# A ten-row router, contiguous gate/up weight reads, a VectorE turn of the SwiGLU row and a later last residual in a two-layer mixture of experts

### What is the reference?

```python
coarse = softmax(t @ wg + bg)                     # 4 groups
grp = argmax(coarse); p_grp = coarse[grp]
fine = (t @ we + be).reshape(T, 4, 8)[:, grp]     # the 8 experts of that group
top_p, top_i = top_k(softmax(fine), 2)
w = p_grp * top_p / sum(top_p)
for e in range(32):                               # w_gu 1024 x 1024, w_down 512 x 1024
    a, u = split(t @ w_gu[e], 2)
    out += gate[e] * ((silu(a) * u) @ w_down[e])
```

### What was edited?

The two logit rows of a token, 4 group and 32 expert logits, are laid out as five rows of eight (the group row padded with a very low value), ten rows for the two token blocks. First and second maximum are found in all ten rows at once, and the group is chosen afterwards. The rank matrices and the membership table become bfloat16. The busiest-expert count goes to another bank. The gate/up weights of a lane become a contiguous run of columns instead of every fourth one; VectorE's 32x32 transpose, fed with every fourth column of the SwiGLU row, brings the result into the layout that down needs, in place of TensorE's transpose and a copy. Only two of the first four gathers precede the first gate/up product; the other two stand in its middle, and the last residual product behind it.

```diff
-LG = G4 + NE
+LG = E8 + NE
+GROWS = 1 + G4
...
-        before = sb("before", [P, P])
-        ones = sb("ones", [P, P])
+        before = sb("before", [P, P], BF16)
+        ones = sb("ones", [P, P], BF16)
+        member = sb("member", [P, TB, NE], BF16)
...
-                        cw = w[:, kk, :].rearrange("p (a f q) -> p a q f", a=2, q=LANES)
+                        cw = w[:, kk, :].rearrange("p (a q f) -> p a q f", a=2, q=LANES)
...
-            def turn(es, gd, count, gates_count):
+            def turn(es, ss, gd, gates_count):
                 pe.wait_ge(es.gates_built, gates_count)
-                pe.wait_ge(es.act_done, count)
-                tr(PS[:, B_TR, 0:P], HH, ident[:])
                 for t in range(TB):
-                    last = tr(PS[:, B_TR, (1 + t) * P:(2 + t) * P], gd[:, t], ident[:])
+                    last = tr(PS[:, B_TR, t * P:(t + 1) * P], gd[:, t], ident[:])
...
-                pe.wait_ge(es.turned_taken, count * 2 - 1)
+                pe.wait_ge(ss.act_done, count)
...
-                mm(PS[:, B_GU, 0:NE], before[:], member[:, 0, :], start=True, stop=True)
-                mm(PS[:, B_GU, NE:2 * NE], ones[:], member[:, 0, :], start=True, stop=False)
-                mm(PS[:, B_GU, NE:2 * NE], before[:], member[:, 1, :], start=False, stop=True)
-                mm(PS[:, B_GU, 2 * NE:3 * NE], ones[:], member[:, 0, :], start=True, stop=False)
-                mm(PS[:, B_GU, 2 * NE:3 * NE], ones[:], member[:, 1, :], start=False, stop=True).then_inc(ranks_psum, 1)
-                residual(1, 1)
+                mm(PS[:, B_GU, 0:2 * NE], before[:], member[:, :, :], start=True, stop=True)
+                mm(PS[:, B_GU, NE:2 * NE], ones[:], member[:, 0, :], start=False, stop=True,
+                   skip_group_check=True).then_inc(ranks_psum, 1)
+                for t in range(TB):
+                    last = mm(PS[:, B_TR, 0:NE], ones[:], member[:, t, :], start=(t == 0), stop=(t == TB - 1),
+                              skip_group_check=True)
+                last.then_inc(ranks_psum, 1)
                 pe.wait_ge(rows_scaled, TB * (l + 1))
-                for q, bank in enumerate((B_XG, B_Y, B_TR, B_XG)):
+                def first_chunks(q):
                     if q == 3:
                         pe.wait_ge(es.gather_taken, 1)
-                    gather(es, 0, 0, q, bank, group_is_first=True)
+                    gather(es, 0, 0, q, (B_XG, B_Y, B_TR, B_XG)[q], group_is_first=True)
+                first_chunks(0)
+                first_chunks(1)
...
                 def fill_taken(k):
+                    if k == 4:
+                        first_chunks(2)
+                        first_chunks(3)
                     if k % 2 == 0:
                         pe.wait_ge(es.gather_taken, k // 2 + 1)
 
                 begin(0, 0, 0, fill_taken)
+                residual(1, 1)
                 gather(es, 1, 1, 0)
...
-                first_max(logit[:, :, 0:G4], G4, 2, 3, 4)
-                vt(R(0, G4), logit[:, :, 0:G4], wide_(R(2, 1), G4), ALU.subtract).then_inc(router_in, 1)
-
-                own.link(vt(rt4, logit[:, :, G4:LG].rearrange("p t (g j) -> p t g j", g=G4),
-                            R(4, G4).unsqueeze(3).to_broadcast([P, TB, G4, E8]), ALU.mult))
-                own.link(red(R(5), rt4.rearrange("p t g j -> p t j g"), AX, ALU.add))
-                first_max(R(5), E8, 6, 3, 7)
-                own.link(stt(out=R(10), in0=R(7), scalar=NEG, in1=R(5), op0=ALU.mult, op1=ALU.add))
-                first_max(R(10), E8, 11, 3, 12)
-                own.link(vt(R(14), R(7), R(12), ALU.add))
+                first_max(logit, top1, hot1)
+                own.link(stt(out=rest, in0=hot1, scalar=NEG, in1=logit, op0=ALU.mult, op1=ALU.add))
+                first_max(rest, top2, hot2)
+                own.link(vt(rest, hot1, hot2, ALU.add))
...
+                def times_up(count):
+                    dve.wait_ge(ss.silu_done, count)
+                    vt(HH, HS, PS[:, B_GU, FL:2 * FL], ALU.mult).then_inc(ss.multiplied, 1)
+                    dve.wait_ge(ss.multiplied, count)
+                    nc.vector.transpose(HG.rearrange("p (c s) -> p c s", c=4),
+                                        HH.rearrange("p (j c) -> p c j", c=4)).then_inc(ss.act_done, 1)
```

More of the change, by code:

```diff
@@ L110, in trunk @@
         gain_rows = WK4[0:NG, P:2 * P]
+        before_f = WK4[:, 2 * P:3 * P]
+        ones_f = WK4[:, 3 * P:4 * P]
         QD = WK1[:, :].rearrange("p (h t) -> p h t", h=HEADS)
@@ L141, in trunk, with rows_at, by_block @@
         HH = WK4[:, 1024:1024 + FL]
[L142 to L146, removed]
+        HG = WK4[:, 1280:1280 + P]
+        GT = WK4[:, 1280 + P:1280 + 3 * P]
+        def rows_at(at, n=TB * GROWS, w=E8):
+            return WK3[:, at:at + n * w].rearrange("p (r j) -> p r j", j=w)
+        logit, tried, hot1, hot2, rest = (rows_at(1536 + 80 * i) for i in range(5))
+        top1, top2, first_at = (rows_at(1936 + 10 * i, w=1) for i in range(3))
+        small = WK3[:, 1966:2046].rearrange("p (i t g) -> p i t g", i=10, t=TB)
+        def by_block(r):
+            return r.rearrange("p (t g) j -> p t g j", t=TB)
         gate = WK1[:, 1536:1536 + TB * SW].rearrange("p (t n) -> p t n", t=TB)
@@ L213, in s @@
                 def s(n):
-                    return None if name.startswith("more") and n in ("up_half", "combine_half") else sem(f"{name}_{n}")
+                    return sem(f"{name}_{n}")
                 self.dispatch_built = s("dispatch_built")
@@ L218, in __init__, with s @@
                 self.gather_taken = s("gather_taken")
+                self.combined = s("combined")
+        class StageSems:
+            def __init__(self, name):
+                def s(n):
+                    return sem(f"{name}_{n}")
                 self.up_half = s("up_half")
@@ L221, in __init__ @@
                 self.silu_done = s("silu_done")
+                self.multiplied = s("multiplied")
                 self.act_done = s("act_done")
@@ L227, in __init__ @@
                 self.combine_half = s("combine_half")
-                self.combined = s("combined")
         main_s = [ExpertSems(f"main{l}") for l in range(2)]
         more_s = [ExpertSems(f"more{l}") for l in range(2)]
-        for l in range(2):
-            more_s[l].up_half, more_s[l].combine_half = main_s[l].up_half, main_s[l].combine_half
+        stage_s = [StageSems(f"stage{l}") for l in range(2)]
         more_landed = [sem(f"more{l}_landed") for l in range(2)]
@@ L381, in expert_layer @@
             def expert_layer(l, first_waits):
-                es, xs = main_s[l], more_s[l]
+                es, xs, ss = main_s[l], more_s[l], stage_s[l]
                 for u in range(9):
@@ L386, in expert_layer @@
                     expert_unit(l, u // 3, u // 3, u % 3)
-                freed = (es.up_half, es.up_done, es.down_done)
+                freed = (ss.up_half, ss.up_done, ss.down_done)
                 with sp.Fori(0, NE // 3 - 1) as g:
@@ L397, in expert_layer @@
                 if l == 1:
-                    sp.wait_ge(es.up_half, NE - 2)
+                    sp.wait_ge(ss.up_half, NE - 2)
                     sp.dma_start(GROW, final_norm_g.partition_broadcast(P)).then_inc(final_gain_landed, 16)
@@ L414, in _ @@
             expert_layer(0, {0: [(g_psum, 4)], 5: [(ot_psum, 4)], 7: [(mix_psum, 4)]})
-            es = main_s[0]
+            es = stage_s[0]
             last = {"k0": (es.up_half, 30), "k1": (es.up_done, 30), "v0": (es.down_done, 30), "v1": (es.up_half, 31),
@@ L441, in _ @@
             gp.memset(neg_half[:], -0.5).then_inc(consts_ready, 1)
-            gp.memset(ones[:], 1.0).then_inc(consts_ready, 1)
+            gp.memset(ones_f, 1.0).then_inc(consts_ready, 1)
             pool.wait_ge(consts_ready, 3)
-            gp.affine_select(out=before[:], in_=ones[:], compare_op=ALU.is_ge, fill=0.0, base=-1,
-                             pattern=[[1, P]], channel_multiplier=-1).then_inc(consts_ready, 1)
+            own.link(gp.affine_select(out=before_f, in_=ones_f, compare_op=ALU.is_ge, fill=0.0, base=-1,
+                                      pattern=[[1, P]], channel_multiplier=-1))
+            own.link(gp.tensor_copy(ones[:], ones_f))
+            gp.tensor_copy(before[:], before_f).then_inc(consts_ready, 1)
             gp.iota(slot_iota[:], [[1, CAP]], base=0, channel_multiplier=0,
                     allow_small_or_imprecise_dtypes=True).then_inc(consts_ready, 1)
-            own.link(gp.affine_select(out=chunk_mask_f, in_=ones[:], compare_op=ALU.is_ge, fill=0.0, base=0,
+            own.link(gp.affine_select(out=chunk_mask_f, in_=ones_f, compare_op=ALU.is_ge, fill=0.0, base=0,
                                       pattern=[[1, P]], channel_multiplier=-1))
@@ L487, in expert_layer @@
                     for b in range(2):
-                        pool.wait_ge(es.turned, it * 6 + (3 * b + 3))
+                        pool.wait_ge(ss.turned, it * 6 + (3 * b + 3))
```

(136 more changed lines are left out.)

18 lines of the change are left out of this document (4 added, 14 removed).

### Where does the old version spend its time?

How to read it: one execution, slowest core, us unless ns; L and a number is a source line. 1 busy time by engine, 2 the same in 40 slices (tenths; PEclk the granted TensorE clock), 3 DMA queues, 4 the chain that set the end, 5 groups by cost and what they waited for, 6 DMA issues and landing times.

```text
span 1258.4 us, 22606 instructions
## 1 busy us (share of the span) xinstructions
PE 1190.0 (95%) x9853; PEld 692.0 (55%) x9853; DVE 247.9 (20%) x562; ACT 246.9 (20%) x613; POOL 90.4 (7%) x232
## 2 busy tenths in 40 slices
PE   7999999999999999999969969999999999999995
PEld 6978655554454545444449945654454445445542
DVE  3476521000000000000054381200000000000001
ACT  3564211110110010101054382210101011001101
POOL 1020201000000000000010000100000000000000
PEclk9999798999999999999989989799999999999998
DMA  9525655999999999999998413499999999999995
GB/s 344 173 82 200 264 241 208 430 425 429 428 429 428 428 430 427 429 427 427 428 386 303 173 58 134 187 421 428 425 429 429 428 429 428 429 428 428 427 427 249
DMA packets 50635, 444.35 MB, mean 353 GB/s; under 512 B 8794, under 2 KB 8980, under 8 KB 26004
## 3 DMA queue, kind: packets, MB, share of 16 engines
q1 hardware_dynamic: 50580, 443.54, 85.1%
HBM read 442.48 MB, written 1.05 MB: 352 GB/s over the span
## 4 chain that ended last, share of the span: by engine, by line
PE 86%; DMA 6%; DVE 4%; ACT 3%; issue 1%; POOL 0%; ACTq 0%; POOLq 0%; PEldq 0%; PEld 0%; DVEq 0%
PE PS L770 34%; PE PS L746 13%; PE PS L603 11%; PE PS L787 9%; PE PS L799 6%; PE PS L548 4%; DMA ring<-in_expert_w_gu_dram 3%; DMA ring<-in_w_kv_dram 3%; PE PS L636 1%; PE PS L694 1%; PE PS L777 1%; PE PS L779 1%; ACT WK L1131 1%; PE PS L562 1%; ACT ring L1203 1%
## 5 line engine op out<-in xcount | busy, mean ns | idle before, releaser
L770 PE MATMUL PS<-ring,WK 128*32 128x256 f32 x4096 | 478.8, 633 | 4.1 <-DMA ring<-in_expert_w_gu_dram 4.1
L770 PEld LDWEIGHTS PS<-ring,WK 128*32 128x32 f32 x4096 | 156.4, 127 | 285.6 <-issue 268.3
L746 PE MATMUL PS<-WK,XN 128*128 128x96 f32 x704 | 179.5, 403 | 6.7 <-ACT WK L1131 6.7
L746 PEld LDWEIGHTS PS<-WK,XN 128*128 128x128 f32 x704 | 170.6, 327 | 21.3 <-ACT WK L1131 11.5
L1460 DVE TENSOR_TENSOR WK<-WK,PS 128x128 f32<-128x128 f32 x64 | 18.4, 288 | 713.1 <-ACT WK L1137 713.1
L787 PE MATMUL PS<-ring,WK 128*32 128x256 f32 x2048 | 131.1, 399 | 1.9 <-DVE WK L1464 1.9
L471 POOL TENSOR_TENSOR WK<-WK 128x96 f32<-128x96 f32 x176 | 54.7, 350 | 722.4 <-PE PS L779 700.3
L1137 ACT ACTIVATE WK<-PS 128x128 f32<-128x128 f32 x64 | 17.8, 278 | 444.4 <-PE PS L770 444.4
L1131 ACT ACTIVATE WK<-PS,ffn_gain 128x96 f32<-128x96 f32 x176 | 50.4, 337 | 262.1 <-PE PS L746 262.1
L799 PE MATMUL PS<-XT,WK 32*128 32x256 f32 x1024 | 91.4, 426 | 6.6 <-ACT XT L1141 1.0
L799 PEld LDWEIGHTS PS<-XT,WK 32*128 32x128 f32 x1024 | 40.0, 182 | 88.1 <-issue 54.8
(11 more groups left out here) (215 smaller groups left out, 731.6 us busy)
## 6 DMA issues: line engine op xcount, KB each, us to landing
ring<-in_expert_w_gu_dram SPq DMA_DIRECT2D x128, 2048.0 KB, 22.7
ring<-in_expert_w_down_dram SPq DMA_DIRECT2D x64, 2048.0 KB, 21.6
ring<-in_a_w_in_dram SPq DMA_DIRECT2D x8, 2048.0 KB, 15.2
ring<-in_w_kv_dram SPq DMA_DIRECT2D x4, 2048.0 KB, 28.8
ring<-in_a_w_out_dram SPq DMA_DIRECT2D x2, 2048.0 KB, 7.9
ring<-in_b_w_q_dram SPq DMA_DIRECT2D x2, 2048.0 KB, 19.7
ring<-in_b_w_out_dram SPq DMA_DIRECT2D x2, 2048.0 KB, 16.3
H<-in_x_dram SPq DMA_DIRECT2D x2, 512.0 KB, 4.1
```

Of the source, the lines that this page charges most:

```text
L746: last = mm(PS[:, bank, j * width:(j + 1) * width], rows_of(t, k), pd[:, t], start=(t == 0), stop=(t == TB - 1))
L770: last = mm(PS[CAP * q:CAP * (q + 1), B_GU, 0:2 * FL].rearrange("p (a f) -> p a f", a=2), xe(k), cw[:, :, q, :], start=(k == 0), stop=(k = ...
```

### How long did it take before?

| | before |
|---|---|
| time, median of 3 (us) | 1256.61 (1252.87 to 1258.21) |
| profiled execution: its time, its span (us) | 1260.16, 1258.4 |
| PE busy, DVE busy, ACT busy (us) | 1190.0, 247.9, 246.9 |
| share of the chain that ended last: PE, DMA, DVE | 86%, 6%, 4% |
| HBM read (MB), over the span (GB/s) | 442.48, 352 |
| L770 (gate/up) PE busy (us), records | 478.8, 4096 |
| L787 (down) PE busy (us), records | 131.1, 2048 |

### What was expected?

Mixtures were taken as paced by weight transfers, so only their earlier restart counts: 8 us per mixture, 16 in both, plus 1 us at the last expert, giving 1239.5 us, range 1231 to 1248.

### What happened to the run time?

Change in run time: -0.74%.

| | before | after |
|---|---|---|
| time, median of 6 (us) | 1255.69 (1252.87 to 1258.21) | 1246.15 (1243.04 to 1251.9) |
| profiled execution: its time, its span (us) | 1260.16, 1258.4 | 1246.69, 1244.9 |
| PE busy (us) | 1190.0 | 1011.9 |
| gate/up PE busy (us) | 478.8 | 291.0 |
| gate/up waiting for weights (us) | 4.1 | 165.2 |

The ratio to the kernel before is 0.9926, with a 95% interval of 0.9902 to 0.9949: 9.5 us faster, where 17 were forecast. The six runs of before include the three of the time given above.

The account below looks back on a forecast made before the run.

Parts of the forecast that it names:

- the last expert: At the end of the kernel: the last expert's shorter gate/up adds 1 us of gain.
- 8 us for each mixture: Start of each mixture: 10 us earlier transfers less a pause of about 2 us; 16 us in both.
- 10 us earlier: First freed slot of a mixture: savings of together 11 us, less 1 us for the dispatch table.
- the middle of a mixture is paced by transfers: Mid-mixture: an expert's weights need 14.7 us at 429 GB/s; whatever TensorE saves there turns into waiting.
- the stride was what made gate/up twice as long: Gate/up products: reading every fourth column doubles their time; contiguous, 7.43 us should become 3.7 us per expert.
- the later slots lose only about 2 us of the early start: Second and third slot: gathers and residual now stand between, so transfers pause about 2 us per mixture.
- the router: Routing after the logits, 792.1 to 797.0: fourteen steps instead of 25 save about 1.9 us.
- the first half of gate/up: First expert of a mixture, before the transfers start again: contiguous reading saves 1.9 us.
- gathers ahead of the first gate/up: Before the first gate/up: half of the 7.37 us of gathers moves behind, saving 3.7 us.
- ranks, dispatch table and residual together: After routing: ranks save 1.6 us, the residual leaving the path 1.87, less 1 us for the dispatch table.
- The prediction's slower rival: TensorE's clock falls to 0.68 through waiting: 15.3 us per expert, 39 us over 64 experts, 1279 us; slower 0.04.
- the first mixture passes its share on: After the first mixture: its 8 us gain is kept, as K/V weights follow through the same full queue.

### Why was the prediction right in direction and too high in size?

The main cause of the 9.5 us: the weights of a mixture stream at 428 GB/s in both kernels, and the changed kernel frees the third slot of its ring, by the first expert's down product, 6.4 us earlier after the logits in the first mixture and 3.4 us in the second. Together that is 9.8 us, and the last expert adds about 1.2; from the first mixture's logits to the end the trace is 11.0 us shorter. When a repeated product delayed that third slot by about 3.5 us in each mixture, with the first two left where they were, the kernel took 1252.3 us against 1256.8 for the kernel before, and the gain fell from 9.5 to 4.5 us. When all four first gathers stood ahead of gate/up again, so that the first slot came free 3.4 and 3.3 us later but the third within 0.9 us of where it was, it took 1245.3 us against 1256.8, and nothing was lost.

The forecast was 8 us for each mixture and 1 for the last expert. The mixtures gave 9.8 instead of 16, 6.2 us less. Of these, 4.9 were missing already at the first slot (forecast 10 us earlier, measured 7.6 and 7.5), by two terms named below; 1.3 were lost between the first slot and the third (forecast 2 us in each mixture, measured 1.2 and 4.1). That the medians show 9.5 us and the trace 11.0 stays open; the interval of the ratio reaches from 6.4 to 12.3 us.

- **Right: the middle of a mixture is paced by transfers.** Gate/up fell from 478.8 to 291.0 us busy and its waiting for weights rose from 4.1 to 165.2 us. With the reading of gate/up changed alone the kernel took 1253.0 us against 1256.4, though gate/up was busy 190.1 us less.
- **Right: the stride was what made gate/up twice as long.** At full clock the 32 products of an expert take 3.45 us now, 7.3 us before; forecast were 3.7. The Trainium skill, page "SBUF — State Buffer", section "Door 1: The DMA port swizzle", says that SBUF is read in 16-byte lines and wants two hits per line. Every fourth float32 is one hit per line, so the trace agrees that this is slower; that the lines are the reason no run here shows.
- **Wrong in the second mixture: that the later slots lose only about 2 us of the early start.** Measured, the first slot is reloaded 7.6 and 7.5 us earlier, the third 6.4 and 3.4, so 1.2 and 4.1 us are lost. Two gathers now stand inside the first gate/up and the residual behind it, so between first and third reload lie 14.4 us in the second mixture (796.11 to 810.52) instead of 10.3; two units fill only 9.8 us of that. The two mixtures differ mainly by where the granted clock was low. In the first, the down product of the first expert took 3.47 us at 0.54 before and takes 1.86 us at 1.00 after (the two lines below, before and after), a gain of 1.6 us that no step of the prediction held. In the second, the second half of gate/up takes 3.07 us at 0.61 in the kernel after, where it takes 1.86 us at 1.00 in the first mixture, a loss of 1.2. Together that is 2.8 of the 3.1 us between them. The first of these brought the sum nearer to the forecast, and that is luck.

```profile
210.45 3.47 PE PS L787 x32
...
203.09 1.86 PE PS L804 x32
```

- **Mis-sized: the router.** Forecast 1.9 us, measured 0.6 and 0.8 us (4.89 us before, 4.28 and 4.06 after). The chain has 15 steps where it had 23 (the prediction counted 14 and 25), but each goes over ten rows: 0.24 to 0.25 us for 80 elements where the steps over 16 took 0.17 to 0.19.
- **Mis-sized: the first half of gate/up.** Forecast 1.9 us saved, measured 0.5 and 0.4 (3.7 to 3.20 and 3.28 us). The granted clock was 0.58 and 0.56 there; the same half at 1.00 takes 1.86 us. The prediction took the full saving for a place where the clock was low.
- **About right:** gathers ahead of the first gate/up 3.4 us less (7.37 to 4.02; forecast 3.7); ranks, dispatch table and residual together 2.8 us less (796.95 to 800.90 before, 787.43 to 788.56 after; forecast 2.5). With router and half of gate/up these make 7.4 us, nearly all of the 7.5 in the second mixture.
- **Right: no loss by the clock.** The prediction's slower rival was a clock of 0.68, at which an expert would take longer than its weights. The granted clock was 0.88 in the middle of the second mixture, while the transfers kept to 428 GB/s. An expert took 11.6 us of TensorE (79.2% of 14.7) where 10.4 were forecast, which is still less than the 14.7 us of its weights.
- **Right: the first mixture passes its share on.** From the logits of the first mixture to those of the second the trace is 6.2 us shorter (610.4 to 604.2), beside 6.4 us at the third slot.
- **About right: the last expert.** From the landing of the last unit to the end it takes 12.5 us now (1232.4 to 1244.9). Before it is an estimate, as no wait shows that landing: 1239.8 plus one unit of 4.9, or 13.7 us. That is 1.2 us, forecast 1.

The profiled executions differ by 13.5 us, more than the medians; 2.5 us of that lie ahead of the first mixture (logits end at 181.65 and 179.12). In the kernel with the gate/up reading alone changed, which is the same as before up to there, they ended at 179.94, so at least 1.7 us of this come and go without the change.

### What carries over to other kernels?

In a kernel that streams weights through a ring, an engine that is 98% busy need not be what sets the pace: look at the DMA share and rate of the same window, and count what a faster product saves only where the transfers stand still. When a stage begins with a full ring, don't stop at the first slot that it frees; walk the first four or five slots through the queue at one unit's transfer time, as here time was won only by the moment from which the queue no longer runs dry. Work moved off the path to the first slot can land on the path to the third.

### What did the runs show of the hardware?

Half a gate/up whose weights TensorE reads by every fourth float32 took the same time at a granted clock of 0.61 as at 1.00; with contiguous weights it did not. Windows: length, busy time by engine, granted clock, DMA share, GB/s. Whole contiguous gate/up halves of the kernel after, at low and full clock (1.0 is 2.4 GHz, 0.5 is 1.2 GHz):

```profile
792.57:795.85 3.28, 3.28 (x34) 1.38 (x33) 0.00 (x0) 0.57 (x2) 3.28 (x12) 0.56 0.00 0
...
195.69:197.55 1.86, 1.86 (x33) 0.93 (x33) 0.00 (x0) 1.81 (x3) 0.00 (x0) 1.00 1.03 440
```

A contiguous half of the kernel before with only the gate/up reading changed, at the low clock throughout:

```profile
195.61:199.20 3.59, 3.59 (x36) 1.67 (x40) 0.00 (x0) 1.85 (x3) 0.00 (x0) 0.50 0.00 0
```

A strided half of the changed kernel with the gate/up reading put back:

```profile
792.96:796.72 3.76, 3.76 (x34) 1.24 (x33) 0.00 (x0) 0.57 (x2) 3.38 (x12) 0.61 0.02 4
```

A whole strided gate/up, two halves, of the kernel before:

```profile
835.23:842.50 7.27, 7.27 (x68) 2.28 (x60) 0.00 (x0) 0.37 (x1) 0.00 (x0) 1.00 1.01 428
```

The contiguous half takes 3.59 us at 0.50, 3.28 us at 0.56 and 1.86 us at 1.00. The strided half takes 3.76 us at 0.61 and 3.64 us (half of 7.27) at 1.00. So removing the stride halves the time at full clock and saves 0.5 us or less just behind the router, where the clock is low.
